# Experts' weights: second halves loaded from ScalarE's queue, first halves from SP's

## The chip, the cores and the metric

One core of one Trainium2 chip runs the whole program. The metric is the time of one execution in microseconds of the device. The kernel before takes 1787.7 us, the median of three runs (1787.66 to 1788.3).

## The reference

A decoder trunk of two layers over 256 tokens of 1024 channels, in float32. The first layer is a state-space mixer with a dense SwiGLU, the second an attention with a mixture of experts: each token goes to 2 of 8 experts. Between them stand root-mean-square norms and residual sums. The change concerns the experts alone:

```python
def expert_block(args):
    xb, e = args
    return jnp.dot(jax.nn.silu(jnp.dot(xb, w1[e])) * jnp.dot(xb, w3[e]), w2[e])
```

`w1` and `w3` are 1024 x 3584 for each expert, `w2` is 3584 x 1024: 42 MB of float32 weights per expert (in pieces of 1 MiB), each read once.

## The kernel before

The program is written by hand for each engine, with semaphores between them. Here is what matters of the expert stage.

**Pieces.** An expert's weights come as 42 pieces of 1 MiB (`PER_EXPERT`), in the order of the table `ORDER` that `swiglu_pieces` makes. A unit is 512 of the 3584 hidden columns; there are 7. Its `w1`, `w3` and `w2` are two pieces each, a first half (k = 0) and a second half (k = 1) of the rows. In steady flow six pieces repeat: w1 of unit j (two), w2 of unit j-1 (two), w3 of unit j (two). First halves thus have even numbers and second halves odd ones.

**The way of a piece.** SP loads it into one of 7 places of `raw` (`RING`, line 395 ff.). ScalarE copies it to `high`, rounded to fp32r (`make_high`, line 532). VectorE subtracts that from `raw` and writes `low` (`make_low`, line 922). `high` and `low` have 3 places each (`SPLIT`). PE then makes three products (high x high, low x high, high x low, lines 1201 to 1203) for each 128 x 512 block of the piece: 12 matmuls of a piece for each block of 128 tokens.

**Who waits for whom.** A load waits until `low_ready` counts the piece seven places ahead of it: VectorE is then done with that place of `raw`. A high part waits for the landing of its own piece and for `used`, PE being done with the piece three places ahead. A low part waits for its high part, and PE for the low part. The queues of instructions are in order on each engine, so what ScalarE and VectorE do besides stands between the parts: ScalarE moves the transposed hidden rows out (`hidT_hi`, line 564) and computes silu (line 574); VectorE multiplies by the gate (line 956), makes `hidT_lo` (line 940), and at an edge between experts adds four sums to the result (line 1175), for which PE waits before it starts the next expert's second unit.

**Program order.** ScalarE's `swiglu` (line 550) walks the pieces with a `Splitter`: `walk.upto(n)` makes the high parts up to piece n, between the waits for PE. `begin(i)` does the first pieces of expert i, `rest(i)` the others and, at its end, the first three high parts of expert i+1. Both stand in a loop over the experts, and each in two forms, for one and for two blocks of 128 tokens (`by_blocks`, line 262, branches on the count). In these runs the first expert has two blocks and the other seven one. SP's loop over the experts holds nothing but the loads.

Of the kernel before, what the change touches and what calls it, by code (L numbers as in the profile page):

```python
# [14 lines left out]
P = 128  # L15
# [13 lines left out]
E, FE = 8, 3584  # L29
BK = 512  # L30
# [16 lines left out]
RING = 7  # L47
SPLIT = 3
# [3 lines left out]
UNITS = FE // BK  # L52
BLOCKS = S // P
STEPS = BLOCKS * UNITS
FFN_STEPS = NT * (FULL + 1)


def swiglu_pieces(units, tail):


    order = []
    for j in range(units + 1):
        if j < units:
            order += [("w1", j, 0), ("w1", j, 1)]
        if j >= 1:
            order += [("w2", j - 1, 0)] + [("w2", j - 1, 1)] * (not (tail and j == units))
        if j < units and not (tail and j == units - 1):
            order += [("w3", j, 0), ("w3", j, 1)]
    return order
# [5 lines left out]
ORDER = swiglu_pieces(UNITS, False)  # L75
# [5 lines left out]
MOE0 = O0 + 2 * (D // BK)  # L81
PER_EXPERT = len(ORDER)
# [3 lines left out]
FIRST_UP = 3  # L86
# [30 lines left out]
def trunk(nc, a, out):  # L117

    ctx = ExitStack()
    with ctx:  # L120
        def sb(name, shape, dt=F32):
            return ctx.enter_context(nc.sbuf_tensor(name, shape, dt))
# [3 lines left out]
        def sem(name):  # L126
            if name not in sems:
                sems[name] = ctx.enter_context(nc.semaphore(name))
            return sems[name]
# [46 lines left out]
        raw = sb("raw", [P, RING, PIECE])  # L176
# [90 lines left out]
        def after(base, j, b, blocks):  # L267


            return base + BLOCKS * j + (b + 1) * (BLOCKS // blocks)  # L270

        def product_rows(bank):

            return ps[:, bank:bank + 2, :].rearrange("p b n -> p (b n)")

        landed = [sem(f"piece_landed_{k}") for k in range(RING)]

        def piece(buf, n, down=False):

            return buf.rearrange("p (k n) -> p k n", k=2 if down else 4)  # L280
# [7 lines left out]
        def width(order, j, units):  # L288

            return TAIL if order is FFN_ORDER and j == units - 1 else BK  # L290
# [13 lines left out]
        def expert_pieces(make, i, at):  # L304


            return Splitter(make, MOE0 + at, MOE0 + PER_EXPERT + SPLIT, i)

        block = ctx.enter_context(nc.Block())


        @block.sync
        def _(sp):
# [30 lines left out]
            def load(n, src, down=False, cols=BK):  # L344

                if n >= RING:
                    sp.wait_ge(sem("low_ready"), n - RING + 1)
                dst = piece(raw[:, n % RING, :], n, down)
                sp.dma_start(dst[:, :, 0:cols] if cols < BK else dst, src).then_inc(landed[n % RING], 16)

            def up_rows(w, k):

                return w.rearrange("(k p) n -> p k n", p=P)[:, 4 * k:4 * k + 4, :]
# [26 lines left out]
            for c, (kind, j, k) in enumerate(FFN_ORDER):  # L380
                n = FFN0 + c
# [9 lines left out]
            for first, end, w in ((KV0, Q0, a["w_kv"]), (Q0, O0, a["w_q"][0]), (O0, MOE0, a["w_o"][0])):  # L391
                for n in range(first, end):
                    c, k = divmod(n - first, 2)
                    load(n, up_rows(w, k)[:, :, c * BK:(c + 1) * BK])
            with sp.Fori(0, E) as i:
                for c, (kind, j, k) in enumerate(ORDER):
                    n = MOE0 + c
                    w = a[f"moe_{kind}"][0, bass.ds(i, 1)]
                    if kind == "w2":
                        at = j * BK + k * 2 * P  # L400
                        src = w[:, at:at + 2 * P, :]
                    else:
                        src = w[:, 4 * k * P:4 * (k + 1) * P, j * BK:(j + 1) * BK]
                    sp.wait_ge(sem("low_ready"), i * PER_EXPERT + n - RING + 1)
                    sp.dma_start(piece(raw[:, n % RING, :], n, kind == "w2"),
                                 src.rearrange("o (k p) n -> p (o k) n", p=P)).then_inc(landed[n % RING], 16)
            for t in range(NT):
                sp.wait_ge(sem("x_final"), t + 1)
                sp.dma_start(out[0, t * P:(t + 1) * P, :], x[:, t, :]).then_inc(sem("stored"), 16)
# [89 lines left out]
        def _(act):  # L499
# [25 lines left out]
            def make_high(n, i):  # L525

                act.wait_ge(landed[n % RING], 16 * (n // RING + 1) + i * (16 * PER_EXPERT // RING))
                if n in TAIL_PIECES:
                    act.wait_ge(sem("ffn_tail"), 32)
                if n >= SPLIT:  # L530
                    act.wait_ge(sem("used"), i * PER_EXPERT + n - SPLIT + 1)
                nc.scalar.activation(high[:, n % SPLIT, :], raw[:, n % RING, :], ACT.Copy)\  # L532
                    .then_inc(sem("high_ready"), 1)

            pieces = Splitter(make_high, 0, MOE0 + SPLIT)

            def high_of_xT(name):
                for b in range(4):
                    act.wait_ge(sem(name + "_v"), b + 1)
                    high_of(tmpT[:, 2 * b:2 * b + 2, :], xT[0][:, 2 * b:2 * b + 2, :], name + "_high")  # L540

            def used(n, i=0):

                act.wait_ge(sem("used"), i * PER_EXPERT + n + 1)
# [5 lines left out]
            def swiglu(base, i, walk, order, at0, units, blocks, steps, scaled=False):  # L550


                one, at = BLOCKS // blocks, {q: at0 + c for c, q in enumerate(order)}
                end = at0 + len(order)
                for j in steps:
                    if j >= 1:

                        walk.upto(min(at[("w1", j, 0)] + SPLIT if j < units else end, end))
                        for b in range(blocks):
                            act.wait_ge(sem("hid_T"), after(base, j - 1, b, blocks))  # L560
                            m = width(order, j - 1, units) // P
                            if b == 0 and j >= 2:
                                used(at[("w2", j - 2, 1)], i)
                            nc.scalar.activation(hidT_hi[:, b, 0:m, :], ps[:, 2 + b, 0:m * P]  # L564
                                                 .rearrange("p (m s) -> p m s", m=m), ACT.Copy)\
                                .then_inc(sem("hidT_hi"), one)
                    if j < units:
                        walk.upto(min(at[("w1", j, 1)] + SPLIT, end))
                        used(at[("w1", j, 1)], i)
                        w = width(order, j, units)  # L570
                        for b in range(blocks):
                            if j >= 1:
                                act.wait_ge(sem("hid_ready"), after(base, j - 1, b, blocks))
                            nc.scalar.activation(gate_sb[b][:, 0:w], ps[:, b, 0:w], ACT.Silu,  # L574
                                                 scale=rstd[:, b:b + 1] if scaled else 1.0)\
                                .then_inc(sem("gate_ready"), one)
# [40 lines left out]
            for b in range(NB):  # L617
# [7 lines left out]
                half, at = b // (NB // 2), (b % (NB // 2)) * GB  # L625
# [71 lines left out]
            for h in range(HEADS + 3):  # L697
# [9 lines left out]
                if h >= 3:  # L707
                    k = h - 3
                    act.wait_ge(sem("o_made"), k + 1)
                    high_of(ps[:, 4 + k % 2, 0:S], xT[0][:, k, :], "o_high")  # L710
                if 2 <= h < HEADS + 2:
                    k = h - 2
# [22 lines left out]
            def begin(i, blocks):  # L735

                if blocks == BLOCKS:
                    act.wait_ge(sem("gathered_1"), i + 1)
                    nc.scalar.activation(xTe[0][:, 1], product_rows(2).rearrange("p (k s) -> p k s", s=P), ACT.Copy)\
                        .then_inc(sem("xTe_high_1"), 1)  # L740
                else:
                    act.sem_inc(sem("xTe_high_1"), 1)
                swiglu(i * STEPS + FFN_STEPS, i, expert_pieces(make_high, i, SPLIT), ORDER, MOE0, UNITS, blocks,
                       range(1))

            def rest(i, blocks, last=False):

                walk = expert_pieces(make_high, i, FIRST_UP + SPLIT - 2)
                swiglu(i * STEPS + FFN_STEPS, i, walk, ORDER, MOE0, UNITS, blocks, range(1, UNITS + 1))
                if not last:  # L750
                    high_of_first_block(i + 1)
                    walk.upto(MOE0 + PER_EXPERT + SPLIT)
                used(MOE0 + PER_EXPERT - 1, i)
                for half in range(2):
                    for b in range(blocks):
                        done = nc.scalar.activation(y_rows[:, b, half * BK:(half + 1) * BK],
                                                    ps[:, 4 + 2 * b + half, :], ACT.Copy)
                    done.then_inc(sem("y_rows"), 1)
                act.wait_ge(sem("weighted_T"), i + 1)
                nc.scalar.activation(weightedT, ps[:, 3, :].rearrange("p (t s) -> p t s", t=BLOCKS), ACT.Copy)\  # L760
                    .then_inc(sem("weightedT_ready"), 1)
# [806 lines left out]
```

## Time and profile before

| | |
|---|---|
| median of three runs | 1787.7 us (1787.66 to 1788.3) |
| the profiled execution | 1790.14 us |
| its span, first to last instruction | 1788.4 us |
| mean granted TensorE clock | 0.949 |
| PE busy | 1597.7 us, 89% |
| VectorE busy | 1250.1 us, 70% |
| ScalarE busy | 972.3 us, 54% |
| loads of experts' weights | 336 of 1024 KB, 5.8 us to landing in the median |

Busy times are those of the profile's first part; issues of DMAs, branches and waits don't count as busy. The expert stage runs from about 607 us to 1772 us, and the first expert (two blocks) takes until about 851 us. The landing is the time from the issue to the last byte's semaphore. A share of DMA is the mean busy share of 16 DMA engines, so that overlapping packets can bring it a little over 1.

### The profile page before, as it was taken

Reading aid. Unit: us, or ns where it says so; the run is one execution under the profiler, and the core shown is the slowest. Engines: PE = TensorE matmul, PEld = TensorE weight load, DVE = VectorE, ACT = ScalarE, POOL = GpSimd, SP = SyncE. Lnnn points to the kernel's source line nnn. Section 1 sums busy time; section 2 is a strip of 40 time slices with the busy share of each in tenths; the row PEclk is TensorE's granted clock in tenths of the full one; section 3 lists DMA queues with packets and bytes.
Section 4 is the critical chain, followed back from the end, with each engine's and each line's share of the span. In section 5 each row is a group of like instructions: output and inputs, shape, how many; then the busy total and the mean of one; then the engine's idle time right before and its main releaser. Section 6 shows DMA issues by size and latency. Waiting matters only on the chain.

```text
span 1788.4 us, 20486 instructions
## 1 busy us (share of the span) xinstructions
PE 1597.7 (89%) x7570; PEld 1305.9 (73%) x7571; DVE 1250.1 (70%) x923; ACT 972.3 (54%) x762; POOL 84.5 (5%) x66
## 2 busy tenths in 40 slices
PE   1465989998987899999899999999999999999996
PEld 1343768886876788888688788788788788787884
DVE  7996454455565354454588788888888887888885
ACT  5242444344554244433576676676677677676673
POOL 5660000000000000000000000000000000000000
PEclk9886989998998699999999999999999999999998
DMA  5027735653533055555599799899899899899890
GB/s 121 1 44 206 247 132 174 200 191 130 165 118 106 14 193 178 194 190 171 196 374 375 274 372 360 291 363 342 310 378 334 309 373 338 310 373 328 328 372 36
DMA packets 189410, 425.29 MB, mean 238 GB/s; under 512 B 15376, under 2 KB 18448, under 8 KB 189328
## 3 DMA queue, kind: packets, MB, share of 16 engines
q1 hardware_dynamic: 188640, 421.99, 67.8%
q0 software_dynamic: 720, 2.62, 0.4%
q8 instruction: 33, 0.54, 0.1%
q14 instruction: 17, 0.14, 0.0%
HBM read 419.08 MB, written 1.05 MB: 235 GB/s over the span
## 4 chain that ended last, share of the span: by engine, by line
PE 81%; DVE 10%; issue 4%; ACT 3%; SPq 1%; DMA 1%; DVEq 0%; POOL 0%; ACTq 0%; POOLq 0%
PE ps L1201 25%; PE ps L1203 25%; PE ps L1202 25%; PE ps L1231 2%; PE ps L1455 2%; ACT high L532 1%; DVE s_ring L886 1%; DVE s_ring L882 1%; DVE s_work L886 1%; SPq L341 1%; PE ps L1533 1%; DVE s_work L882 1%; DVE xn L990 1%; DVE mix L1175 1%; DVE x L992 1%
## 5 line engine op out<-in xcount | busy, mean ns | idle before, releaser
L922 DVE TENSOR_TENSOR low<-raw,high 128x2048 fp32r<-128x2048 f32 x393 | 895.8, 2291 | 360.4 <-ACT high L532 359.9
L532 ACT ACTIVATE high<-raw 128x2048 fp32r<-128x2048 f32 x393 | 752.4, 1917 | 353.9 <-PE ps L1203 332.2
L1201 PE MATMUL ps<-high,xT_hi 128*128 128x512 f32 x1376 | 550.9, 400 | 29.1 <-DVE mix L1175 13.8
L1203 PE MATMUL ps<-high,xT_lo 128*128 128x512 f32 x1376 | 543.7, 395 | 0.0
L1202 PE MATMUL ps<-low,xT_hi 128*128 128x512 f32 x1376 | 543.2, 395 | 0.0
L1201 PEld LDWEIGHTS ps<-high,xT_hi 128*128 128x128 f32 x1376 | 262.8, 191 | 89.8 <-issue 23.1
L1203 PEld LDWEIGHTS ps<-high,xT_lo 128*128 128x128 f32 x1376 | 263.0, 191 | 56.4
L1202 PEld LDWEIGHTS ps<-low,xT_hi 128*128 128x128 f32 x1376 | 263.4, 191 | 53.2
L1201 PE MATMUL ps<-high,hidT_hi 128*128 128x512 f32 x592 | 232.6, 393 | 2.6 <-DVE hidT_lo L940 2.6
L1202 PE MATMUL ps<-low,hidT_hi 128*128 128x512 f32 x592 | 231.5, 391 | 0.0
L1203 PE MATMUL ps<-high,hidT_lo 128*128 128x512 f32 x592 | 231.4, 391 | 0.0
L564 ACT ACTIVATE hidT_hi<-ps 128x512 fp32r<-128x512 f32 (+1 forms) x75 | 43.1, 592 | 190.5 <-PE ps L1231 190.5
L1201 PEld LDWEIGHTS ps<-high,hidT_hi 128*128 128x128 f32 x592 | 111.8, 189 | 26.3 <-DVE hidT_lo L940 3.1
L1203 PEld LDWEIGHTS ps<-high,hidT_lo 128*128 128x128 f32 x592 | 111.8, 189 | 23.5
L1202 PEld LDWEIGHTS ps<-low,hidT_hi 128*128 128x128 f32 x592 | 111.9, 189 | 23.0
L940 DVE TENSOR_TENSOR hidT_lo<-ps,hidT_hi 128x512 fp32r<-128x512 f32 (+1 forms) x75 | 49.8, 679 | 59.9 <-ACT hidT_hi L564 59.9
L574 ACT ACTIVATE late<-ps 128x512 f32<-128x512 f32 x63 | 37.0, 599 | 40.6 <-PE ps L1203 25.8
L476 POOL TENSOR_TENSOR s_work<-s_ring,s_work 128x1024 f32<-128x1024 f32 (+1 forms) x16 | 48.3, 3019 | 21.5 <-DVE s_work L886 10.5
L956 DVE TENSOR_TENSOR late<-late,ps 128x512 f32<-128x512 f32 x63 | 42.3, 681 | 9.3 <-PE ps L1203 9.3
L1231 PE MATMUL ps<-ident,late 128*128 128x128 f32 x296 | 43.2, 275 | 5.2 <-DVE late L956 5.2
L1231 PEld LDWEIGHTS ps<-ident,late 128*128 128x128 f32 x296 | 36.2, 143 | 14.1 <-DVE late L956 3.7
L1291 PE MATMUL ps<-ident,s_ring 32*128 32x32 f32 x64 | 7.0, 289 | 39.5 <-ACT s_ring L597 39.5
(275 smaller groups left out, 904.3 us busy)
## 6 DMA issues: line engine op xcount, KB each, us to landing
raw<-in_moe_w SPq DMA_DIRECT2D x336, 1024.0 KB, 5.8
raw<-in_ffn_w SPq DMA_DIRECT2D x31, 1024.0 KB, 5.1
raw<-in_s_w_glu SPq DMA_DIRECT2D x8, 1024.0 KB, 9.9
raw<-in_w_kv SPq DMA_DIRECT2D x8, 1024.0 KB, 5.0
raw<-in_w_q SPq DMA_DIRECT2D x4, 1024.0 KB, 5.0
raw<-in_w_o SPq DMA_DIRECT2D x4, 1024.0 KB, 5.1
raw<-in_ffn_w SPq DMA_DIRECT2D x4, 512.0 KB, 4.5
gain_a<-in_norms POOLq DMA_DIRECT2D x3, 512.0 KB, 4.0
```

The lines of the kernel that those rows point to most:

```text
L476: nc.gpsimd.tensor_tensor(dst, left[:, g, :].rearrange("p g (o i) -> p g o i", o=1).broadcast_to([P, GB, n, CH]), right[:, :, g].rearrange ...
L532: nc.scalar.activation(high[:, n % SPLIT, :], raw[:, n % RING, :], ACT.Copy)\
L564: nc.scalar.activation(hidT_hi[:, b, 0:m, :], ps[:, 2 + b, 0:m * P] .rearrange("p (m s) -> p m s", m=m), ACT.Copy)\
L574: nc.scalar.activation(gate_sb[b][:, 0:w], ps[:, b, 0:w], ACT.Silu, scale=rstd[:, b:b + 1] if scaled else 1.0)\
L882: chain(TT(dst, left[:, g, :].rearrange("p g (o i) -> p g o i", o=1).broadcast_to([P, GB, n, CH]), right[:, :, g].rearrange("p n (g o) -> ...
L922: TT(low[:, n % SPLIT, :], raw[:, n % RING, :], high[:, n % SPLIT, :].bitcast(F32), ALU.subtract)\
L940: TT(hidT_lo[:, b, 0:m, :], ps[:, 2 + b, 0:m * P].rearrange("p (m s) -> p m s", m=m), hidT_hi[:, b, 0:m, :].bitcast(F32), ALU.subtract).th ...
L956: ins = TT(hid[b][:, 0:w], gate_sb[b][:, 0:w], up3, ALU.mult)
L1201: mm(out, left[0], right[0], start=first, stop=False)
L1202: mm(out, left[0], right[1], start=False, stop=False)
L1203: return mm(out, left[1], right[0], start=False, stop=last)
L1231: last = nc.tensor.transpose(ps[:, 2 + b, f * P:(f + 1) * P], hid[b][:, f * P:(f + 1) * P], ident[:])
```

## The change

The loads of the experts are split between two queues. A function `expert_load` issues one piece's load on the engine that it is given. SP keeps the pieces of even number, and of the first expert also the odd ones up to piece 8. ScalarE issues the odd ones: `make_high_and_load` makes the high part of piece n and then issues the load of piece n+6 (`RING - 1`), if that is odd; at an expert's end this is a piece of the next expert. The load's own wait is unchanged: `low_ready` must have counted the piece seven ahead, n-1, the one just before that high part. For the last expert nothing is loaded beyond its end (`make_last`).

```diff
--- before.py
+++ after.py
@@ -306,6 +306,20 @@
 
             return Splitter(make, MOE0 + at, MOE0 + PER_EXPERT + SPLIT, i)
 
+        def expert_load(eng, i, c):
+
+            kind, j, k = ORDER[c]
+            n = MOE0 + c
+            w = a[f"moe_{kind}"][0, i:i + 1] if isinstance(i, int) else a[f"moe_{kind}"][0, bass.ds(i, 1)]
+            if kind == "w2":
+                at = j * BK + k * 2 * P
+                src = w[:, at:at + 2 * P, :]
+            else:
+                src = w[:, 4 * k * P:4 * (k + 1) * P, j * BK:(j + 1) * BK]
+            eng.wait_ge(sem("low_ready"), i * PER_EXPERT + n - RING + 1)
+            eng.dma_start(piece(raw[:, n % RING, :], n, kind == "w2"),
+                          src.rearrange("o (k p) n -> p (o k) n", p=P)).then_inc(landed[n % RING], 16)
+
         block = ctx.enter_context(nc.Block())
 
 
@@ -392,18 +406,12 @@
                 for n in range(first, end):
                     c, k = divmod(n - first, 2)
                     load(n, up_rows(w, k)[:, :, c * BK:(c + 1) * BK])
-            with sp.Fori(0, E) as i:
-                for c, (kind, j, k) in enumerate(ORDER):
-                    n = MOE0 + c
-                    w = a[f"moe_{kind}"][0, bass.ds(i, 1)]
-                    if kind == "w2":
-                        at = j * BK + k * 2 * P
-                        src = w[:, at:at + 2 * P, :]
-                    else:
-                        src = w[:, 4 * k * P:4 * (k + 1) * P, j * BK:(j + 1) * BK]
-                    sp.wait_ge(sem("low_ready"), i * PER_EXPERT + n - RING + 1)
-                    sp.dma_start(piece(raw[:, n % RING, :], n, kind == "w2"),
-                                 src.rearrange("o (k p) n -> p (o k) n", p=P)).then_inc(landed[n % RING], 16)
+            for c in range(PER_EXPERT):
+                if c % 2 == 0 or c < SPLIT + RING - 1:
+                    expert_load(sp, 0, c)
+            with sp.Fori(1, E) as i:
+                for c in range(0, PER_EXPERT, 2):
+                    expert_load(sp, i, c)
             for t in range(NT):
                 sp.wait_ge(sem("x_final"), t + 1)
                 sp.dma_start(out[0, t * P:(t + 1) * P, :], x[:, t, :]).then_inc(sem("stored"), 16)
@@ -533,6 +541,19 @@
                     .then_inc(sem("high_ready"), 1)
 
             pieces = Splitter(make_high, 0, MOE0 + SPLIT)
+
+            def make_high_and_load(n, i, last=False):
+
+                make_high(n, i)
+                c = n - MOE0 + RING - 1
+                if c % 2 and c < PER_EXPERT:
+                    expert_load(act, i, c)
+                elif c % 2 and not last:
+                    expert_load(act, i + 1, c - PER_EXPERT)
+
+            def make_last(n, i):
+
+                make_high_and_load(n, i, last=True)
 
             def high_of_xT(name):
                 for b in range(4):
@@ -740,12 +761,12 @@
                         .then_inc(sem("xTe_high_1"), 1)
                 else:
                     act.sem_inc(sem("xTe_high_1"), 1)
-                swiglu(i * STEPS + FFN_STEPS, i, expert_pieces(make_high, i, SPLIT), ORDER, MOE0, UNITS, blocks,
+                swiglu(i * STEPS + FFN_STEPS, i, expert_pieces(make_high_and_load, i, SPLIT), ORDER, MOE0, UNITS, blocks,
                        range(1))
 
             def rest(i, blocks, last=False):
 
-                walk = expert_pieces(make_high, i, FIRST_UP + SPLIT - 2)
+                walk = expert_pieces(make_last if last else make_high_and_load, i, FIRST_UP + SPLIT - 2)
                 swiglu(i * STEPS + FFN_STEPS, i, walk, ORDER, MOE0, UNITS, blocks, range(1, UNITS + 1))
                 if not last:
                     high_of_first_block(i + 1)
```

How the instructions move on ScalarE, in the part for one block, between the silu of one unit and the next. In brackets stand the semaphores an instruction waits for; `late` is the buffer that silu writes. Before:

```order
L574 ACTIVATE late<-ps 128x512 [waits hid_ready,used]
L532 ACTIVATE high<-raw 128x2048 [waits used,piece_landed_1]
L531 REGISTER_ALU [waits piece_landed_2]
L532 ACTIVATE high<-raw 128x2048 [waits used]
L531 REGISTER_ALU [waits piece_landed_3]
L532 ACTIVATE high<-raw 128x2048 [waits used]
L531 REGISTER_ALU [waits piece_landed_4]
L532 ACTIVATE high<-raw 128x2048 [waits used]
```

And now, in a unit of the same kind, with the names of the weights and the lines of the changed program (540 is the high part, 320 the load, 585 the hidden rows, 595 silu):

```order
L540 ACTIVATE high<-raw 128x2048 [waits used,piece_landed_1]
L319 REGISTER_ALU
L320 ISA [waits low_ready]
L320 DMA raw<-in_moe_w2 128x2x1024
L565 REGISTER_ALU
L595 ACTIVATE late<-ps 128x512 [waits hid_ready,used]
L540 ACTIVATE high<-raw 128x2048 [waits used,piece_landed_2]
L540 ACTIVATE high<-raw 128x2048 [waits used,piece_landed_3]
L319 REGISTER_ALU
L320 DMA raw<-in_moe_w3 128x4x512 [waits low_ready]
L539 REGISTER_ALU [waits piece_landed_4]
L540 ACTIVATE high<-raw 128x2048 [waits used]
```

Behind every second high part there is now a register step, a wait for `low_ready` and a DMA, in front of the silu or of the next high part.

On SP, the loop over the experts began so before, with w1, w3, w1 and w2 in pairs:

```order
L405 DMA raw<-in_moe_w1 128x4x512
L404 REGISTER_ALU
L405 ISA
L405 DMA raw<-in_moe_w1 128x4x512
L404 REGISTER_ALU
L405 DMA raw<-in_moe_w3 128x4x512
L404 REGISTER_ALU
L405 DMA raw<-in_moe_w3 128x4x512
L404 REGISTER_ALU
L405 ISA
L405 DMA raw<-in_moe_w1 128x4x512
```

And now, from the second expert on:

```order
L320 DMA raw<-in_moe_w1 128x4x512
L319 REGISTER_ALU
L320 DMA raw<-in_moe_w3 128x4x512
L319 REGISTER_ALU
L320 ISA
L320 DMA raw<-in_moe_w1 128x4x512
L319 REGISTER_ALU
L320 DMA raw<-in_moe_w2 128x2x1024
```

One of each pair is left on SP. In all, the listing of ScalarE's program grows from 486 to 604 rows; the rows of PE and VectorE keep their number and order.

## Rows read from the trace of the kernel before

**Rows 1.** Page, part 4: chain of waits that ended last, by engine.
```profile
PE 81%; DVE 10%; issue 4%; ACT 3%; SPq 1%; DMA 1%; DVEq 0%; POOL 0%; ACTq 0%; POOLq 0%
```

**Rows 2.** Windows, steady flow and one expert; columns in the first row.
```profile
core 0: us, PE busy (x) PEld busy (x) DVE busy (x) ACT busy (x) POOL busy (x), PEclk, DMA share, GB/s
1280.00:1360.00 80.00, 80.00 (x364) 66.22 (x363) 70.32 (x39) 59.53 (x39) 0.00 (x0) 1.00 1.02 376
1396.00:1526.00 130.00, 127.28 (x577) 104.13 (x577) 108.49 (x67) 89.81 (x60) 0.00 (x0) 0.99 0.93 339
```

**Rows 3.** Waits from 851 to 1655 us: total, times, longest (us).
```profile
DVE low L922 <- ACT high L532: 109.5, 171, 8.8
ACT high L532 <- PE ps L1203: 108.6, 153, 6.7
```

**Rows 4.** Waits of SP's queue from 850 us on, same columns.
```profile
SPq L405 <- DVE low L922: 726.8, 286, 10.6
```

**Rows 5.** Line 405, the experts' loads on SP: min/median/max.
```profile
L405 SPq DMA_DIRECT2D raw<-in_moe_w x336: 372/373/396, 480.9 to 1740.5; - x168
...
DMA to landing us min/median/max: 4.6/5.8/8.3
```

**Rows 6.** Timeline of ScalarE, one unit: start us, us, instruction, idle before.
```profile
1418.45 1.91 ACT L532 ACTIVATE high<-raw 128x2048 fp32r<-128x2048 f32 x1
1420.71 0.60 ACT L574 ACTIVATE late<-ps 128x512 f32<-128x512 f32 x1 [0.35 <-issue]
...
1423.38 1.92 ACT L532 ACTIVATE high<-raw 128x2048 fp32r<-128x2048 f32 x1 [0.26 <-PE ps L1203]
1426.10 1.92 ACT L532 ACTIVATE high<-raw 128x2048 fp32r<-128x2048 f32 x1 [0.80 <-PE ps L1203]
1428.82 1.92 ACT L532 ACTIVATE high<-raw 128x2048 fp32r<-128x2048 f32 x1 [0.80 <-PE ps L1203]
```

**Rows 7.** Timeline of VectorE, the same unit.
```profile
1416.79 2.28 DVE L922 TENSOR_TENSOR low<-raw,high 128x2048 fp32r<-128x2048 f32 x1
...
1423.14 4.49 DVE L922 TENSOR_TENSOR low<-raw,high 128x2048 fp32r<-128x2048 f32 x2 [0.46 <-ACT high L532]
1428.05 2.29 DVE L922 TENSOR_TENSOR low<-raw,high 128x2048 fp32r<-128x2048 f32 x1 [0.41 <-ACT high L532]
1430.77 2.29 DVE L922 TENSOR_TENSOR low<-raw,high 128x2048 fp32r<-128x2048 f32 x1 [0.43 <-ACT high L532]
1432.98 0.68 DVE L956 TENSOR_TENSOR late<-late,ps 128x512 f32<-128x512 f32 x1
```

**Rows 8.** Timeline of SP, the load behind 1423.38 us.
```profile
1408.68 0.37 SPq L405 DMA_DIRECT2D raw<-in_moe_w  x1
```

**Rows 9.** Timeline of PE in that unit: w3 begins, transposes begin.
```profile
1425.90 0.39 PE L1201 MATMUL ps<-high,xT_hi 128*128 128x512 f32 x1
...
1434.07 0.60 PE L1231 MATMUL ps<-ident,late 128*128 128x128 f32 x4
```

**Rows 10.** Line 489, loads issued by POOL: min/median/max.
```profile
L489 POOL DMA_DIRECT2D gain_a<-in_norms x3: 530/530/707, 124.7 to 574.6; - x3
```

**Rows 11.** Timelines at one edge between experts: ScalarE, VectorE, PE.
```profile
1516.26 3.72 ACT L532 ACTIVATE high<-raw 128x2048 fp32r<-128x2048 f32 x2 [0.71 <-issue]
...
1531.56 1.91 ACT L532 ACTIVATE high<-raw 128x2048 fp32r<-128x2048 f32 x1
...
1518.21 4.49 DVE L922 TENSOR_TENSOR low<-raw,high 128x2048 fp32r<-128x2048 f32 x2 [1.72 <-ACT high L532]
...
1526.79 2.28 DVE L922 TENSOR_TENSOR low<-raw,high 128x2048 fp32r<-128x2048 f32 x1
...
1525.92 0.49 PE L1201 MATMUL ps<-high,xT_hi 128*128 128x512 f32 x1 [2.19 <-DVE mix L1175]
```

**Rows 12.** Line 262, branch on an expert's blocks: min/median/max (ns).
```profile
L262 PEldq COMPARE_BRANCH  x27: 71/208/4812, 597.5 to 1767.9; - x27
L262 ACTq COMPARE_BRANCH  x18: 37/45/54, 601.5 to 1645.6; - x18
```

## Prediction

> **What bounds the kernel now.** Start with the chain of waits that ended last: TensorE makes 81% of it, DMA 1% [rows 1]. The expert stage (from about 607 us to 1772 us) is the stretch the change touches, so read the windows next [rows 2]. From 1280 to 1360 us, six pieces per unit in steady flow, PE is busy 80.00 of 80.00 us. DMA there is at share 1.02 with 376 GB/s: it too is nearly full. Over one whole expert of 130 us, PE is busy for 127.28 us and DMA runs at 339 GB/s. So PE sets the pace, and DMA keeps up with little to spare inside an expert and some to spare at its edges.
>
> Which of the two ends the waits? The waits from 851 to 1655 us answer: ScalarE's high parts wait for PE's matmuls (108.6 us), VectorE's low parts for ScalarE (109.5 us), and in that list no engine waits for a weight piece to land [rows 3]. The DMA queue itself waits the other way: SP stood 726.8 us for low parts, that is, for a free place in the ring [rows 4]. Loads are made to wait by the consumers, not the consumers by the loads.
>
> How early are they? An issue takes 373 ns on SP, a landing 4.6 to 8.3 us after it, 5.8 in the median [rows 5]. Take the tightest piece of a unit, the second half of w3: its load is issued at 1408.68 us [rows 8], and the high part that reads it starts at 1423.38 us [rows 6]. That is 14.7 us, against 8.3 us for the slowest landing: 6.4 us to spare at the least.
>
> **The change, part by part.** Unit by unit a piece's second half has an odd number, so SP keeps the first halves and ScalarE issues the second halves, each behind the high part six pieces ahead of it.
>
> *What SP loses.* 21 issues per expert at 0.373 us: work that SP did between waits of 726.8 us [rows 4, 5], and no one waited for it. Worth 0. The even pieces keep their own waits for their own low parts, so they start as before.
>
> *When the odd pieces start.* Before: when the low part seven ahead is done. After: at that moment or when ScalarE reaches the place, the later of the two. In the unit shown, the low parts released at 1419.07 (1416.79 + 2.28), at about 1425.39 (first of the pair from 1423.14, 4.49/2) and at 1430.34 us (1428.05 + 2.29) [rows 7] belong to places whose high parts start at 1418.45, 1423.38 and 1428.82 us [rows 6]. ScalarE is there first each time, so the loads start when they did. Cost 0. At the edge of an expert ScalarE stands longer at another wait: one low part is done at 1529.07 us (1526.79 + 2.28), and the high part of that place starts at 1531.56 [rows 11]. That load goes out 2.5 us late; the 6.4 us cover it.
>
> *What ScalarE gains.* 21 issues per expert, each a wait and an issue ahead of whatever ScalarE does next. No row of the trace before shows an issue from ScalarE. The nearest are SP's 373 ns [rows 5] and POOL's 530 to 707 ns [rows 10]. I take SP's, 0.37 us, since it loads the same bytes by the same kind of queue, and keep 0.71 us as the upper bound. Below nothing is excluded: an issue on ScalarE removes nothing ScalarE did before. I also let the issue start only after the high part has ended, the worse of two cases. Then, place by place [rows 6, 7, 9]:
> - Behind the second half of w2: the high part ends at 1420.36, an issue would end at 1420.73 to 1421.07. Silu (L574) started at 1420.71: 0.0 to 0.4 us late, and so is the high part behind it, and the low part from 1423.14, which was idle waiting for it. That low part ends at about 1425.39 and PE first reads it at 1425.90. 0.5 us to spare: hidden, if narrowly at the upper bound. If the issue runs beside the high part, nothing is late at all.
> - Behind the second half of w3: released at 1425.39, issued by 1425.76 to 1426.10. The next high part started at 1426.10: 0.0 us late.
> - Behind the second half of w1: released at 1430.34, done by 1431.05. The pitch of the high parts is 2.72 us, so the next is due at 1431.54: 0.0 us late.
>
> *At the edge between experts* the path does run through ScalarE: high part at 1516.26, two low parts from 1518.21, the four sums, and PE starts at 1525.92 after 2.19 us idle [rows 11]. The first high part of that pair has an even number, and the load stands behind the second one, whose low part follows back to back. Nothing new stands between the silu ahead of 1516.26 and it. Cost 0.
>
> **Sum: 0 us.** The profiled execution took 1790.14 us and should again; that is 2.4 us (0.14%) above the median of the runs shown, 1787.7 us. I forecast 1788.0 us, with 0.3 us for the longer ScalarE program. A difference under 0.2% (3.6 us) can't be told from none here.
>
> Two rules of the Trainium skill bear on this, and neither is in the sum. Under "DMA: Bandwidth & Descriptors", "Issuing engines are not separate DMA queues", DMAs from different engines share the same 16 DMA engines and only the issuer's time is saved; by that rule there is no bandwidth to win, and SP's saved time is worth 0 by rows 4. Under "Queues, rings and completion order" of the same page, each DMA engine takes turns between the queues that have work; by that rule a piece could land later by what its neighbour takes, some 2.8 us, so that the 6.4 us spare would shrink to 3.6 us and the sum would stay 0.
>
> **The rivals.**
> 1. *The issue blocks ScalarE far longer than on SP (slower).* For: no row shows one from ScalarE, and it stands in the busiest in-order stream of the stage. Against: rows 5 and 10 agree within a factor of two. From what point it decides: behind w3 the next low part (1428.05) passes a delay on, 0.43 us are taken up before the second low part at 1430.77, and the product at 1432.98 ends at 1433.66, 0.41 us ahead of the transposes at 1434.07 [rows 7, 9]. So an issue may block for 0.71 + 0.84, about 1.5 us from its release. At 2.5 us each of some 42 units (six per expert, seven experts) loses 1.0 us: 42 us, 1830 us. Chance 0.07.
> 2. *Two queues move less than one (slower).* For: share 1.02 and 376 GB/s, so DMA has no reserve inside an expert [rows 2]. Against: 339 GB/s over the whole expert, and 6.4 us to spare. If each piece takes a share x longer than its 2.80 us (16.8 us per unit of six), 36 pieces fall behind by 101x us: PE waits from x = 6%, and at 10% by 10.1 - 6.4 = 3.7 us per expert, 26 us for seven: 1814 us. Chance 0.07. By the rule on turns above, PE would wait from x = 4% on; I count that in the chance, not in the price.
> 3. *The longer program stalls ScalarE at a branch (slower).* The listing of its instructions grows from 486 to 604 rows. PE's branches show what a stall costs: 208 ns in the median, 4812 at most; ScalarE's took 37 to 54 ns, never more [rows 12]. One stall of 4.8 us in front of 1516.26 at each of six edges would be 29 us: 1817 us. Chance 0.03, as nothing of it is seen on ScalarE.
> 4. *Loads land earlier and someone gains (faster).* No one waits for a landing [rows 3], so the price is 0. The most that is open is a branch stall of PE (4.8 us) that other traffic may shorten: 1783 us. Chance 0.04.
>
> **How the numbers follow.** No change within 0.2% has 0.79; rivals 1 to 3 make slower 0.17; faster 0.04. The forecast's own range is 1784.2 to 1791.4 us and holds about 0.79. To leave no more than 2 in 10 outside, and to take in rival 1 and 2 just past their thresholds and the upper bound of an issue (0.71 us, with the first place a little late), I go to 1796 us above and keep 1784 below.
>
> **What would show it.** Right: PE still 80 of 80 us in a steady window; issues from ScalarE at about 0.4 us each, at the same times as SP's had been; landings up to 8.3 us, perhaps to 11, and no wait for a landing; the edge gap on PE still 2.2 us. Wrong: a gap on PE in front of the first half of w3 (1425.90) or in front of the transposes (rival 1), high parts released by a DMA (rival 2), a branch of ScalarE in the microseconds (rival 3).

## The result, and the profile after

| | before | after |
|---|---|---|
| median beside each other | 1787.68 us (4 runs) | 1844.41 us (4 runs, 1842.26 to 1846.36) |
| ratio | | 1.0319, 95% interval 1.0301 to 1.0337 |
| profiled execution | 1790.14 us, span 1788.4 | 1842.26 us, span 1840.5 |

The change costs 57 us, 3.2%. The forecast was no change, and the range ended at 1796 us. The profiled executions differ by 52.1 us.

Inside an expert nothing has moved. Windows of the kernel after, steady flow and one whole expert period of 140 us:

```profile
core 0: us, PE busy (x) PEld busy (x) DVE busy (x) ACT busy (x) POOL busy (x), PEclk, DMA share, GB/s
...
1030.00:1110.00 80.00, 80.00 (x362) 66.18 (x361) 70.01 (x37) 59.72 (x39) 0.00 (x0) 1.00 0.99 366
...
1400.00:1540.00 140.00, 128.43 (x578) 105.00 (x577) 108.59 (x66) 89.80 (x61) 0.00 (x0) 0.95 0.86 314
```

PE is busy 80.00 of 80.00 us as in [rows 2]. Over a whole expert it works 128 us (127 before), but in 140 us instead of 130. The loads, by engine (count, min/median/max of the issue in ns, first and last start), and their landing:

```profile
L320 SPq DMA_DIRECT2D raw<-in_moe_w x172: 367/373/397, 480.0 to 1791.2; - x172
L320 ACTq DMA_DIRECT2D raw<-in_moe_w x164: 374/379/423, 617.6 to 1793.8; - x164
...
DMA to landing us min/median/max: 4.7/5.7/10.6
```

An issue takes ScalarE 379 ns; a landing takes 5.7 us in the median and 10.6 at most. The loss shows in the waits from 851 to 1710 us (total, times, longest):

```profile
DVE low L943 <- ACT high L540: 159.2, 171, 10.4
...
ACT high L540 <- PE ps L1224: 107.3, 146, 6.6
...
PE ps L1222 <- DVE mix L1196: 60.9, 6, 11.1
ACT high L540 <- issue: 56.1, 7, 9.6
```

The last two of these in the kernel before, from 851 to 1655 us, which holds the same six edges:

```profile
PE ps L1201 <- DVE mix L1175: 11.9, 6, 2.2
...
ACT high L532 <- issue: 4.9, 7, 0.8
```

PE now waits 60.9 us instead of 11.9 for the adds at the six edges between experts. ScalarE stands for 56.1 us instead of 4.9 in front of high parts, for nothing but its own "issue". Go to one edge. ScalarE, VectorE and PE of the kernel after (start us, us, idle before in brackets) at its fifth edge, the counterpart of [rows 11], which show the sixth (in the kernel before PE's waits at the second to the sixth edge differ by 0.01 us):

```profile
1421.57 0.60 ACT L595 ACTIVATE late<-ps 128x512 f32<-128x512 f32 x1 [0.58 <-PE ps L1224]
1431.78 3.71 ACT L540 ACTIVATE high<-raw 128x2048 fp32r<-128x2048 f32 x2 [9.61 <-issue]
...
1433.72 4.49 DVE L943 TENSOR_TENSOR low<-raw,high 128x2048 fp32r<-128x2048 f32 x2 [10.40 <-ACT high L540]
1438.13 0.68 DVE L977 TENSOR_TENSOR late<-late,ps 128x512 f32<-128x512 f32 x1
1438.73 2.47 DVE L1196 TENSOR_TENSOR mix<-mix,ps 128x512 f32<-128x512 f32 x4
...
1441.42 0.79 PE L1222 MATMUL ps<-high,xT_hi 128*128 128x512 f32 x1 [11.09 <-DVE mix L1196]
```

Between the silu and the high part ScalarE was idle 0.71 us before and is idle 9.61 us now, 8.90 us more. PE's wait grew from 2.19 to 11.09 us, by the same 8.90 us. No DMA issue stands there. What stands there are two branches of ScalarE: the loop's at 1421.64 us and the one on the count at 1428.11 us. After the first the next instruction comes at 1427.47, after the second at 1431.61: 5.8 and 3.5 us. Before, they were 1515.03 to 1515.28 and 1515.89 to 1516.10: 0.2 us each. The rows of the branches themselves say nothing (min/median/max in ns):

```profile
L262 ACTq COMPARE_BRANCH  x18: 38/45/54, 600.7 to 1700.5; - x18
```

They take 54 ns at most, as in [rows 12]: the stall is a hole behind the row, not a long row. What fills the hole is in part 3 of the page of the kernel after (packets, MB, share):

```profile
q1 hardware_dynamic: 116128, 250.01, 39.8%
q10 hardware_dynamic: 72512, 171.98, 25.9%
...
q14 instruction: 55, 0.45, 0.1%
```

The same row of the page before:

```profile
q14 instruction: 17, 0.14, 0.0%
```

A packet of q14 is 8192 bytes of program. Before, none came between 855 and 1649 us. Now six come per expert. At this edge one falls into the hole behind the first branch (1425.8 us) and two in that behind the second (1429.1 and 1429.4); those at 1419.9, 1432.2 and 1496.1 us are met while the program runs on.

A second, smaller cost follows the gap. Windows of PE behind the edge, first after, then before:

```profile
1441.42:1446.42 5.00, 5.00 (x12) 3.94 (x13) 3.15 (x5) 0.00 (x0) 0.00 (x0) 0.50 0.34 138
```

```profile
1525.92:1530.92 5.00, 5.00 (x17) 4.03 (x18) 3.15 (x5) 0.00 (x0) 0.00 (x0) 0.66 0.51 170
```

Behind the gap of 11.09 us the granted clock is 0.50 (1.2 GHz) for the whole 5 us and PE gets 12 matmuls done; behind the one of 2.19 us it is 0.66 in the mean and 17. At the second to the fifth edge it is 0.50 each time, at the sixth, behind 10.85 us, 0.71.

The account: six gaps grew by 5.28, 8.86, 8.60, 8.69, 8.89 and 8.66 us, 49.0 together (the first is the two-block expert's). From the start of the first gap to that of the seventh it is 832.00 us for 776.50, 55.5 more, so 6.5 us, some 1.1 per edge, lie behind the gaps. That fits the low clock: 5 matmuls fewer in 5 us, at 0.22 us each (80 us over 364, [rows 2]), are 1.1 us. The stretches ahead and behind took 3.4 us less; why stays open.

### The profile page after: what moved, and what is told of

The parts are those of the page before. It is cut to its first block, busy times and chain, and to the rows that moved or that the text cites. A ratio compares the mean times of both kernels' runs of the same rounds, so it can differ in the third digit from the quotient of the medians.

```text
span 1840.5 us, 20383 instructions
## 1 busy us (share of the span) xinstructions
PE 1605.2 (87%) x7570; PEld 1312.1 (71%) x7571; DVE 1251.1 (68%) x923; ACT 972.1 (53%) x762; POOL 84.5 (5%) x66
## 4 chain that ended last, share of the span: by engine, by line
PE 77%; DVE 10%; issue 7%; ACT 3%; SPq 1%; DMA 1%; DVEq 0%; ACTq 0%; POOL 0%; POOLq 0%
PE ps L1222 24%; PE ps L1224 24%; PE ps L1223 24%; PE ps L1252 2%; ACT high L540 2%; PE ps L1476 2%; DVE mix L1196 1%; DVE s_ring L907 1%; DVE s_ring L903 1%; DVE s_work L907 1%; SPq L355 1%; DVE low L943 1%; DVE s_work L903 1%; DVE xn L1011 1%; DVE x L1013 1%
## 6 DMA issues: line engine op xcount, KB each, us to landing
raw<-in_s_w_glu SPq DMA_DIRECT2D x8, 1024.0 KB, 10.2
```

## The experiments

Each ran on one chip beside the kernel before; ratios are to that. Where an expectation gives an edge gap on PE, it counts from the start of the last matmul ahead of it, 0.6 us more than the profile's idle time: 2.8 us there are 2.19 us here.

**Queue or length?** `e1_pad_only` leaves all loads on SP and gives ScalarE's loop the length that it has in the change, 432 instructions, with semaphore increments in place of the loads. `e2_one_form` keeps the change's loads on ScalarE, but its loop holds the one-block form alone, without the branch on the count, 198 instructions.

```diff
 e1: behind each odd place
+                c = n - MOE0 + RING - 1
+                if c % 2:
+                    for k in range(2 + (ORDER[c % PER_EXPERT][0] in ("w1", "w2"))):
+                        act.sem_inc(sem(f"pad_{k}"), 1)
 e2: ScalarE's loop
+            by_blocks(act, 0, rest)
+            begin(1, 1)
-            with act.Fori(0, E - 1) as i:
-                by_blocks(act, i, rest)
-                by_blocks(act, i + 1, begin)
+            with act.Fori(1, E - 1) as i:
+                rest(i, 1)
+                begin(i + 1, 1)
```

> The kernel before, all loads on SP; on ScalarE, behind the same high parts where the change issues a load, two or three increments of unused semaphores stand instead, so that its loop over the experts holds 432 instructions as in the changed kernel (before: 320). Theory (length of ScalarE's loop: it is fetched again at every edge between experts, and the branches there wait for it): slow as the changed kernel, 1835 to 1850 us, PE gaps of 11 to 12 us at six edges, some 50 instruction packets in queue 14. Rival (the second DMA queue, or an issue from ScalarE, is what makes ScalarE's branches wait): 1786 to 1790 us, gaps of 2.8 us.

> The changed kernel with its loads on ScalarE, but ScalarE's loop over the experts 2 to 7 holds only the form for one block of tokens (198 instructions instead of 432); it leaves out ScalarE's branch on the count there, which these inputs don't need. Theory (length of the loop): back to 1785 to 1790 us, edge gaps 2.8 us or less. Rival (second queue): 1835 to 1850 us, gaps stay above 10 us.

Measured: e1 1842.96 us, ratio 1.0301 (1.0278 to 1.0324), without any second queue; e2 1775.23 us, 0.9929 (0.9906 to 0.9953), with all of it; that is 10 us below the least that was expected. Packets of program in e1 (part 3 of its page), then its waits of PE for the adds:

```profile
q14 instruction: 49, 0.40, 0.1%
```

```profile
PE ps L1209 <- DVE mix L1183: 57.3, 6, 10.7
```

and the same two views of e2:

```profile
q10 hardware_dynamic: 72512, 171.98, 26.8%
...
q14 instruction: 19, 0.16, 0.0%
```

```profile
PE ps L1224 <- DVE mix L1198: 10.4, 7, 2.0
```

So the whole loss is there with the instructions and without the loads, and gone with the loads and without the instructions. As causes of the loss, a second queue that moves less (rival 2) and a long issue (rival 1) are out.

**Slope or step?** `e3_pad_42` has one increment at each odd place (loop of 362), `e4_pad_84` two (404).

```diff
-                    for k in range(2 + (ORDER[c % PER_EXPERT][0] in ("w1", "w2"))):
+                    for k in range(1):
```

> As e1_pad_only, but one increment behind each place: a loop of 362 instructions. Theory (length): either still 1786 to 1790 us, if the loop still fits, or near 1844 us; if what is kept is four packets of 8 KB (128 instructions of 64 bytes each), it fits. Rival (second queue): 1786 to 1790 us.

> As e1_pad_only, but two increments behind each place: a loop of 404 instructions. Theory (length): a step, not a slope: 1786 to 1790 us if it still fits four packets of 8 KB, else 1820 to 1850 us. A slope (some 42 us for 84 of 112 instructions) would speak for a cost of each instruction instead. Rival (second queue): 1786 to 1790 us.

Measured: e3 1835.97 us, 1.0261 (1.0234 to 1.0287), 48 packets; e4 1844.85 us, 1.031 (1.0282 to 1.0339), 49 packets. It is a step: 42 more instructions cost nearly all that 112 do. A loop of 362 is stalled already.

**Is the gain of e2 the split's?** `e5_one_form_sp` is the kernel before with the edit of e2's loop: all loads on SP.

> All loads stay on SP; ScalarE's loop over the experts 2 to 7 holds the one-block form alone (143 instructions between the loop's branches) and no branch on the count (it leaves out that branch, so it computes the reference only where those experts have one block). If the short loop makes e2_one_form faster than the kernel before, and the split of the queues is worth nothing: 1775 us, within 0.2% of e2's ratio 0.9929, edge gaps on PE 2.0 to 2.2 us, an expert's edge period 19.4 us against 21.45. If the split itself had gained something: above 1780 us.

Measured: 1775.11 us, 0.9926 (0.9907 to 0.9946). With the split and without it the ratios differ by 0.0003, and each is known to 0.002: the split is worth nothing that can be seen here, and the gain is that of the short loop. Which part of it gains is taken up next.

**The same gain with both forms?** `e6_merged_sp` puts `begin` and `rest` of an expert under one branch, loads on SP; `e7_merged_act` does that to the changed kernel.

```diff
+            def whole(i, blocks, last=False):
+                begin(i, blocks)
+                rest(i, blocks, last)
-            by_blocks(act, 0, begin)
             with act.Fori(0, E - 1) as i:
-                by_blocks(act, i, rest)
-                by_blocks(act, i + 1, begin)
-            by_blocks(act, E - 1, lambda i, blocks: rest(i, blocks, last=True))
+                by_blocks(act, i, whole)
+            by_blocks(act, E - 1, lambda i, blocks: whole(i, blocks, last=True))
```

> All loads on SP; begin and rest of one expert stand under one branch on the count, so an expert has one such branch less, the loop is 314 instructions for 320, and loop-back and branch stand ahead of begin, where the sequencer reaches them while ScalarE still has three short copies to do. Both forms are kept. If the steps of the loop in front of the high part at 1516.26 us are what e2_one_form saved: 1774 to 1778 us, edge gap on PE 2.0 to 2.3 us, no more fetches of ScalarE's instructions per expert than before (none between 855 and 1649 us). If a loop of 314 at another place in the program is fetched anew: 1800 us or more.

> The change with begin and rest of one expert under one branch: loop of 427 instructions, odd loads on ScalarE's queue. It is fetched anew at every expert (5 to 6 packets of q14). If a fetch costs what its place lets through: the two stalls, some 5 and 3.7 us, begin at about 1509.4 us of the old time axis and the first high part behind them is due at 1512.2, so some 6 us per edge are lost and 2.3 gained: 1795 to 1820 us. If the length alone decides: 1840 us as the change. If the stalls hide behind the copies: below 1785 us.

Measured: e6 1786.52 us, 0.999 (0.998 to 1.0), a miss: 8.5 us above the most that was expected. e7 1819.46 us, 1.0176 (1.0157 to 1.0196), at the upper end of its first expectation. ScalarE at one edge of e6:

```profile
1511.55 0.60 ACT L760 ACTIVATE late<-ps 128x512 f32<-128x512 f32 x1
1512.17 1.28 ACT L532 ACT_TABLE_LOAD   x1
1513.46 1.92 ACT L532 ACTIVATE high<-raw 128x2048 fp32r<-128x2048 f32 x1
1515.39 1.28 ACT L574 ACT_TABLE_LOAD   x1
1516.69 0.60 ACT L574 ACTIVATE late<-ps 128x512 f32<-128x512 f32 x1
1517.19 3.71 ACT L532 ACTIVATE high<-raw 128x2048 fp32r<-128x2048 f32 x2
```

The branches are gone from between silu and high part (0.5 us from start to start, 1.31 in the kernel before), but two table loads of 1.28 us have come in. The loop's start now has two ways in, one behind an exponential and one behind a silu, so the tables are loaded anew in each pass. In e7, which has the table loads as well, the stall stands where `begin` now is:

```profile
1400.23 0.60 ACT L781 ACTIVATE late<-ps 128x512 f32<-128x512 f32 x1
1407.16 1.28 ACT L540 ACT_TABLE_LOAD   x1 [6.33 <-issue]
```

6.33 us instead of 9.61. The two stalls are about as long as before (5.0 us behind the branch at 1397.74 us, 3.5 behind the one at 1403.37), but a high part and three short copies run until 1400.83 us, under the first of them: the place of a branch decides how much of its stall is seen.

**Length or place?** `e8_pad_42_moved` puts 42 increments at the start of ScalarE's program, so that e3's loop of 362 lies further on.

```diff
+            for k in range(42):
+                act.sem_inc(sem("shift"), 1)
             act.wait_ge(sem("lam_in"), 80)
```

> The loop of 362 instructions of e3_pad_42, with 42 semaphore increments at the start of ScalarE's program, so that it begins at instruction 386 and ends at 748 instead of 344 and 706. If only the loop's length counts: 1836 us, ratio to before 1.024 to 1.029, some 48 packets of q14, as in e3. If what counts is how many 8 KB blocks (128 instructions of 64 bytes, the size of a q14 packet) the loop touches, three here (384 to 767) against four there (256 to 767): 1790 us and some 20 packets.

Measured: 1838.98 us, 1.0277 (1.0259 to 1.0296), 48 packets. It looked like length alone. But the test had assumed that the blocks of the program store begin at the program's first instruction. The trace says where they begin. Times at which packets of q14 come that go with ScalarE, and how many rows ScalarE has in the trace by then:

```
kernel before           186.21 us: 64 rows   409.20 us: 192   538.55 us: 318
e8, 42 rows put ahead    16.21 us: 57        329.52 us: 189   516.77 us: 307
```

(Others go with VectorE's count: 61, 189, 314, 450.) The steps are 128 rows for 8192 bytes, so 64 bytes a row, and they stay where they are in the program when the code moves: at about 64, 192, 320 and, carried on, 448, 576, 704, 832. Counted in the same rows, the old loop is 371 to 690, inside the three blocks from 320 to 703 with some 13 rows to spare; e3's is 373 to 734 and e8's 415 to 776, each in four. Three runs tell place from length: `e9_before_moved`, the kernel before with 64 increments ahead; `e10_pad_42_moved_more`, e3's loop with 87 ahead; `e12_pad_unused`, 42 extra instructions that stand only in the two-block form, which seven of the experts jump over.

```diff
 e12: at both calls, with two increments at each odd place
-                expert_pieces(make_high, i,
+                expert_pieces(make_high_and_pad if blocks == BLOCKS else make_high, i,
```

> The kernel before with 64 semaphore increments at the start of ScalarE's program: its loop keeps its 320 instructions but lies 64 further on. In straight-line code the 8 KB packets of q14 that belong to ScalarE come when its row count passes 64, 192 and 318, in e8_pad_42_moved, with 42 rows put ahead, at 57 to 63, 189 and 307: at fixed places of the program, 128 apart. Theory of blocks: a loop runs without fetches if it lies within three such blocks (320 to 703, 448 to 831, ...); the old loop does (rows 370 to 690), the moved one (434 to 754) lies in four: 1830 to 1845 us, some 48 packets of q14. Theory of length alone (the limit lies between 320 and 362): 1788 to 1791 us and 17 to 20 packets.

> The loop of 362 instructions of e3_pad_42 moved by 87 instead of e8's 42, so that it lies at rows 459 to 821, within the three blocks 448 to 831. Theory of blocks: no fetches per expert, 1788 to 1794 us, some 20 packets of q14. Theory of length alone: 1836 to 1840 us, as e3 and e8. If the edges of the blocks are off by more than some 10 instructions from where the fetches were seen, this run is slow under both, and only e9 decides.

> The loop of 362 instructions again, but the 42 extra ones stand in the two-block form alone, which experts 2 to 8 jump over: they run exactly the instructions of the kernel before. If the place of the code decides (the loop ends past row 703): 1830 to 1842 us, edge gaps 9 to 12 us, as e3_pad_42. If the cost came from running more instructions: 1788 to 1791 us.

Measured: e9 1837.34 us, 1.0277 (1.0256 to 1.0299); e10 1793.51 us, 1.0035 (1.0024 to 1.0047); e12 1832.14 us, 1.0255 (1.0232 to 1.0279). Packets and PE's wait (the same two views) in e9, whose loop is the old one, instruction for instruction:

```profile
q14 instruction: 49, 0.39, 0.1%
```

```profile
PE ps L1203 <- DVE mix L1177: 58.2, 6, 11.0
```

and in e10, whose loop is 42 longer:

```profile
q14 instruction: 19, 0.16, 0.0%
```

```profile
PE ps L1211 <- DVE mix L1185: 11.9, 6, 2.2
```

The short loop is slow in the wrong place and the longer one is fast in the right one. e12 shows that instructions which seven of eight experts jump over cost nearly as much as those that run (1832.14 us, 1835.97 in e3). In e10 the six waits are those of before; its last edge has a gap of 6.25 us for 1.91, 4.3 us of the 5.3 that it is slower by. All the loops together:

| run | loop's rows | length | blocks of 128 from row 64 | q14 packets | median us |
|---|---|---|---|---|---|
| before | 371 to 690 | 320 | 3 | 17 | 1787.68 |
| after | 375 to 806 | 432 | 4 | 55 | 1844.41 |
| e1 | 375 to 806 | 432 | 4 | 49 | 1842.96 |
| e2 | 664 to 861 | 198 | 3 | 19 | 1775.23 |
| e3 | 373 to 734 | 362 | 4 | 48 | 1835.97 |
| e4 | 375 to 778 | 404 | 4 | 49 | 1844.85 |
| e5 | 619 to 761 | 143 | 2 | 18 | 1775.11 |
| e6 | 352 to 665 | 314 | 3 | 17 | 1786.52 |
| e7 | 354 to 780 | 427 | 4 | 49 | 1819.46 |
| e8 | 415 to 776 | 362 | 4 | 48 | 1838.98 |
| e9 | 435 to 754 | 320 | 4 | 49 | 1837.34 |
| e10 | 460 to 821 | 362 | 3 | 19 | 1793.51 |
| e11 | 354 to 663 | 310 | 3 | 17 | 1773.15 |
| e12 | 373 to 734 | 362 | 4 | 48 | 1832.14 |

The row is counted from the start of ScalarE's program in the trace. By three blocks of 128, the loops that fit and those that don't allow the edge near 320 to lie between 310 and 332.

The table alone doesn't fix the size of a block. Two blocks of 256 rows, with edges at 192, 448, 704 and 960, would sort these runs the same way, as every slow loop begins in rows 320 to 447 and ends in 704 to 831. The packets speak for steps of 128: in each of six passes of e3's loop one comes when ScalarE has come to row 579 and one when it has come to row 702, by the edges at 576 and 704, and 576 is the middle of such a block of 256. No run's time tells the two apart.

**A version that beats both.** `e11_merged_silu` is e6 with a silu of one column ahead of the loop, so that the same table is in place on both ways in.

```diff
             nc.scalar.activation(rs[:, 4, :], rs[:, 4, :], ACT.Exp).then_inc(sem("gap_exp"), 1)
+            nc.scalar.activation(scratch[:], const[:, 0:1], ACT.Silu)
             act.wait_ge(sem("routed"), 1)
```

> e6_merged_sp with one silu of a single column ahead of the loop, so that silu's table is in place on both ways into it. In e6 two table loads of 1.28 us stood in every expert's begin (at 1512.17 and 1515.39 us, none in the kernel before), and the edge gap was 3.2 us where e5 has 2.0. If the loads ate the gain: no table load in the loop, edge gap 2.0 to 2.3 us, 1774 to 1779 us, with both forms kept. If something else holds e6 back: still above 1784 us.

Measured: 1773.15 us, 0.9917 (0.9897 to 0.9936), with both forms kept. ScalarE, then PE, at one edge of e11:

```profile
1502.16 1.93 ACT L532 ACTIVATE high<-raw 128x2048 fp32r<-128x2048 f32 x1
1504.89 0.60 ACT L574 ACTIVATE late<-ps 128x512 f32<-128x512 f32 x1 [0.81 <-PE ps L1207]
1505.38 1.91 ACT L532 ACTIVATE high<-raw 128x2048 fp32r<-128x2048 f32 x1
...
1515.08 0.49 PE L1205 MATMUL ps<-high,xT_hi 128*128 128x512 f32 x1 [1.41 <-DVE mix L1179]
1515.41 0.39 PE L1206 MATMUL ps<-low,xT_hi 128*128 128x512 f32 x1
```

and the 5 us behind it as a window:

```profile
1515.08:1520.08 5.00, 5.00 (x24) 4.16 (x25) 3.79 (x6) 1.45 (x2) 0.00 (x0) 1.00 0.50 163
```

No table load; the high part follows silu after 0.49 us instead of 1.31, and PE waits 1.41 us instead of 2.19. That is 0.8 us. The larger part comes after it: behind this gap the granted clock is 1.00 and PE does 24 matmuls in 5 us where it did 17, 7 times 0.22 us, about 1.5. Together 2.3 us per edge; from one gap to the next an expert takes 127.5 us where it took 129.9, 2.4 less. Six edges make some 14 us, against 15.0 measured.

## Why the prediction was wrong

**What held.** The price of an issue from ScalarE: taken as 0.37 us, 0.379 measured. The odd loads start in time: no wait for a landing, PE 80 of 80 us in steady flow, landings to 10.6 us where "perhaps to 11" stood. Nothing won on SP. By e5 against e2 the sum of all these terms is 0 within 0.2%, as predicted.

**What failed.** The step is "0.3 us for the longer ScalarE program", with rival 3, "The longer program stalls ScalarE at a branch", at 0.03 "as nothing of it is seen on ScalarE". Measured, the longer program cost 55.5 us from the first gap to the seventh, by two branch stalls at each edge. Three things were wrong in the step.

- *The evidence was looked for in the wrong column.* Rows 12 give durations of branches, 37 to 54 ns. They are no longer in the slow kernel, so the sign named for this rival, "a branch of ScalarE in the microseconds", doesn't show either. On ScalarE a stall stands behind the branch, as a hole of 5.8 and 3.5 us, and the row to read was the next instruction's start. PE's 4812 ns in rows 12 look like the same thing in another form: that branch starts at 1648.72 us, and a packet of q8, an instruction queue too, falls into it at 1651.06 us.
- *That there was no stall before was read as a property of ScalarE.* It was one of the loop's place: 320 instructions in three blocks, with some 13 rows to spare on the far side. The change adds 112. Part 3 of the page (17 packets of q14) and their times, with none from 855 to 1649 us, said that the loop ran from the store; how near it was to the edge could be worked out from the same trace and the listing.
- *The size.* The rival had one stall of 4.8 us per edge, 29 us. There are two in the path, 5.8 and 3.5 us, of which 8.9 us reach PE, and about 1.1 us more are lost behind the longer gap: 10 us per edge (6 at the first), 55.5 in all.

(The range of 0.2% is centred on 1787.8 us and not on the 1788.0 forecast; nothing hangs on it.)

The Trainium skill names the mechanism, in "Runtime: NRT & Kernel Launch", section "Instruction fetch mechanics": a taken branch whose target is not in the window of program held on the chip must wait for a DMA of its page. The trace agrees, with 3.2 to 5.8 us per branch in the kernel after and packets of q14 in the holes. By the Trainium skill, same page and section, the store is refilled in blocks of 16 KiB, 256 instructions, and the window is two of them. The trace differs in the size of a refill: packets of 8192 bytes, 128 rows apart. For that size the measurement decides; what is held, three blocks of 128 or two of 256, these runs don't settle.

**Open.** Why three blocks and not four can be kept is not shown. That e3's loop brings a packet in as ScalarE reaches the last step inside it, row 704, suggests that a further place goes to the block behind the loop; a packet's row doesn't say which instructions it carries. By three blocks of 128 no place fits the change's loop of 432 instructions; by two of 256 one that begins at row 448 would. Neither that place nor a smaller split was run, so whether the split of the queues can be had for nothing with both forms kept stays open.

## What to carry to other kernels

Before instructions are added to a loop, look at whether its engine fetches program while the loop runs, and where the fetches lie in straight code: here loops of 320 and 362 instructions cost nothing or 0.3% in one place and 2.6 to 2.8% in another, and code that is jumped over counted like code that runs. A branch stall is read from the next instruction's start, and it costs what the work queued ahead of it does not cover, so put branches where the engine still has work. When loop forms are merged, see to it that every way into the loop leaves the same activation table.

## What the runs showed of the hardware

- The place of unchanged code alone moved the time by 2.8%: 64 increments at the program's start (e9).
- Behind PE's gap at an edge the granted clock of the next 5 us was 1.00 after 1.41 us idle (e11) and 0.66 after 2.19 us (before), worth about 1.5 us. After 10.2 us in e9 it was 0.69, after 11.09 us in the kernel after 0.50.
- The table load in the loop took 1.28 us, twice per expert, and ate nearly the whole gain of e6 (1786.52 us with them, 1773.15 without).
